# Adding the position bias of causal attention scores on TensorE instead of VectorE

## The chip, the cores and the metric

The kernel runs on one core of a Trainium2 chip, as one program. The metric is the device time of one execution in microseconds (us). The engines named below are TensorE (PE in the profile, with its weight loads as PEld), VectorE (DVE), ScalarE (ACT), GpSimd (POOL) and SyncE (SP); each runs its own queue in order and they meet at semaphores.

## What is computed

The reference is one inference step of a decoder layer: a hybrid mixer (differential attention beside a depthwise convolution), cross-attention and a gated FFN, for a prompt of 1024 tokens and for 8 sequences of 4 new tokens. The change touches the attention of the prompt alone:

```python
def diff_weights(s, bias, lam):
    """s: (B, 2, H, Tq, Tk) q.k products of both maps -> softmax1 - lam * softmax2."""
    logits = s.astype(jnp.float32) * ATT_SCALE + bias[None, None]
    p = jax.nn.softmax(logits, axis=-1)
    return p[:, 0] - lam * p[:, 1]

    def one_block(start):          # diff_attention_prompt, 128 queries at a time
        qb = lax.dynamic_slice_in_dim(q2, start, Q_BLOCK, axis=1)
        q_pos = start + jnp.arange(Q_BLOCK, dtype=jnp.int32)
        s = jnp.einsum('bqhjd,bkhjd->bjhqk', qb, k2)
        w = diff_weights(s, rel_bias(q_pos, k_pos, table), lam)
        return jnp.einsum('bhqk,bkhe->bqhe', w.astype(v.dtype), v)
```

There are 4 heads, and each has two maps of 64 channels over the same keys. The bias depends on the distance of query and key, is the same for both maps, and masks the future keys. Beyond a distance of 128 it is one value for a head, so the kernel subtracts that value everywhere and adds what is left to the last 256 keys of a query block alone (128 for the first block).

## The kernel before

The prompt's attention is cut into 32 slots: 4 heads by 8 query blocks of 128 queries, from the last block (`qb` = 7, 1024 keys) down to the first (`qb` = 0, 128 keys). `slot(h, qb)` numbers them; below, e = 7 - qb counts the slots within a head from 0 to 7. A slot runs through four engines:

- TensorE, `scores(h, qb)`, line 1608: waits until both exponentials of the slot before have read their banks (`p_done`), then writes the products of both maps to PSUM, map m in banks 2m and 2m + 1 (line 1616). The two maps use rows 0 to 63 and 64 to 127 of the array. The last product raises `qk_done`.
- VectorE, `att_slot`, line 1136: waits for `qk_done`, adds the bias tile `BIAST` in place in PSUM to the last 256 columns of both maps in one instruction (line 1144), takes the row maxima of all columns (line 1146, `negmax`), does other work (below), waits for both exponentials, and forms the weights softmax1 - lambda*softmax2 in SBUF (lines 1154 to 1160, `w_ok`).
- ScalarE, `att_exp`, line 789: one exponential for each map, from PSUM to SBUF, with the sums (`p_done`).
- TensorE again, one slot later: `turn_weights` (line 1620) waits for `w_ok` and transposes the weights by way of ScalarE's copies (`WT`), `weigh` (line 1631) multiplies them with the values, `turn_out` (line 1640) transposes the result. VectorE copies that into `QK` in `att_out` (line 1130), inside the next slot's `att_slot`.

Heads 0 and 1 and heads 2 and 3 run in different company, and the orders are written out by hand, the same for each slot.

**Heads 0 and 1** (lines 1672 to 1701 of TensorE): between the steps of a slot TensorE transposes 8 pages of cached keys (`turn_page`, line 1644, which ScalarE copies out as `KTS`) and multiplies them with the new tokens' queries (`score_pages`, line 1655; VectorE takes the result in `scores_out`, line 1170). The order within a slot is: pages 6 and 7 of the slot before, its second `score_pages`, `turn_weights` of the slot before, pages 0 to 3, `weigh`, pages 4 and 5, `turn_out`, the first `score_pages`, and then `scores` of the next slot. VectorE does `scores_out` and one tap of the convolution (`conv`, line 1110, eight instructions) between the maxima and `att_out`.

**Heads 2 and 3** (lines 1744 to 1762): `scores` of the slot, `turn_weights` of the slot before, half of the value pages (`value_pages`, line 1730), `weigh`, the other half, `turn_out`. VectorE's only extra work is a small copy, `VST` (line 1236), ahead of `att_slot`.

`BIAST` is built at the start from the bias table and lands by a DMA of GpSimd (line 540, `bias_in`); VectorE waits for it once (line 1181). `IDENT` is the 128x128 identity that every transpose uses. The semaphore `slot_v` is raised twice in a slot by VectorE, after the addition and after line 1157.

Of the kernel before, what the change touches and what calls it, by code (L numbers as in the profile page):

```python
# [23 lines left out]
ALU = mybir.AluOpType  # L24
ACT = mybir.ActivationFunctionType
AX = mybir.AxisListType
ds = bass.ds

P = 128
# [69 lines left out]
def hymba_step(nc, io):  # L99
    ctx = ExitStack()  # L100
    with ctx:
# [18 lines left out]
        QK = at("QK", [P, KT, T], F32, R2A)  # L120
# [8 lines left out]
        IDENT = at("IDENT", [P, P], F32, RC)  # L129
# [4 lines left out]
        BIAST = at("BIAST", [P, NH, 256], F32, RC + 2336)  # L134
# [86 lines left out]
        PS = ctx.enter_context(nc.psum_tensor("PS", [P, 8, 512], F32))  # L221
# [66 lines left out]
        bias_in = sem("bias_in")  # L288
# [45 lines left out]
        slot_v = sem("slot_v")  # L334
# [657 lines left out]
        def _(dve):  # L992
# [104 lines left out]
            with dve.Fori(0, CT // 2) as i:  # L1097
                for s in range(2):
# [4 lines left out]
                    a, b = ST[0], ST[1]  # L1103
# [32 lines left out]
            def att_slot(h, qb, tap=None, between=None):  # L1136
                s = slot(h, qb)
                r = qb % 2
                n = P * (qb + 1)
                near = min(n, 256)  # L1140
                dve.wait_ge(qk_done, s + 1)
                sc = PSF[:, 0:2 * TP].rearrange("p (m n) -> p m n", m=2)
                bias = BIAST[:, ds(h, 1), 256 - near:256].to_broadcast([P, 2, near])
                dve.tensor_tensor(sc[:, :, n - near:n], sc[:, :, n - near:n], bias, ALU.add).then_inc(slot_v, 1)
                dve.wait_ge(slot_v, 2 * s + 1)
                dve.tensor_reduce(NMX2[r], sc[:, :, 0:n], AX.X, ALU.max, negate=True).then_inc(negmax, 1)
                if between is not None:
                    between()
                if tap is not None:
                    conv(tap)  # L1150
                if qb < QT - 1:
                    att_out(h, qb + 1)
                dve.wait_ge(p_done, 2 * s + 2)
                dve.reciprocal(RS2[r], SUM2[r]).then_inc(rsum, 1)
                dve.wait_ge(rsum, s + 1)

                dve.scalar_tensor_tensor(out=RAT[r], in0=SUM2[r][:, 0:1], scalar=NLAM, in1=RS2[r][:, 1:2],
                                         op0=ALU.mult, op1=ALU.mult).then_inc(slot_v, 1)
                dve.wait_ge(slot_v, 2 * s + 2)
                dve.scalar_tensor_tensor(out=PB[r][:, 0, 0:n], in0=PB[r][:, 1, 0:n], scalar=RAT[r],  # L1160
                                         in1=PB[r][:, 0, 0:n], op0=ALU.mult, op1=ALU.add).then_inc(w_ok, 1)

# [32 lines left out]
            for b in range(DB):  # L1195
                for j in range(2):
                    v = SNEW[:, 32 * b:32 * b + 32].rearrange("p (h j q) -> p j h q", h=NH, j=2)[:, j, :, :]
                    x = dve.scalar_tensor_tensor(out=v, in0=v, scalar=OTHER[:, b:b + 1],
                                                 in1=NB[:, :, :].rearrange("p q h -> p h q"),
                                                 op0=ALU.add, op1=ALU.add)  # L1200
# [31 lines left out]
            with dve.Fori(2, NH) as h:  # L1232
# [13 lines left out]
                for n in range(NH):  # L1246
                    x = dve.tensor_copy(PM[:, ds(P * h - 2 * P, P)].rearrange("p (b h r) -> p b h r", b=4, h=NH)[:, :, n, :],
                                        PS[:, 6, :].rearrange("p (b c) -> p b c", b=4)
                                        [:, :, (32 + ROWS) * n:(32 + ROWS) * n + ROWS])
# [215 lines left out]
        def _(pe):  # L1465
# [53 lines left out]
            with pe.Fori(0, 2) as i:  # L1519
                pe.wait_ge(x_taken_a, 4 * i)  # L1520
                pe.wait_ge(x_taken_v, 4 * i)
                for j in range(4):
                    pe.wait_ge(x_in[j], 16 * i + 16)
                    for k in range(KT):
                        x = turn(PS[:, 2 * j + k // 4, P * (k % 4):P * (k % 4) + P], XIN[j][:, P * k:P * k + P])
# [3 lines left out]
            for k in range(KT):  # L1529
                x = turn(PS[:, 0, TS * k:TS * k + TS], XSIN[:, P * k:P * k + P])  # L1530
# [11 lines left out]
            for q in range(DS):  # L1542
                pe.matmul(PS[:, 5, NH * q:NH * q + NH], HOT[:, 384 + P * q:512 + P * q], TAB[:, :],
                          start=True, stop=True)
                pe.matmul(PS[0:TS, 5, 16 + NH * q:16 + NH * q + NH], HOT[:, 896 + TS * q:896 + TS * q + TS], TAB[:, :],
                          start=True, stop=True)
            pe.matmul(PS[:, 5, 32:33], ONES[0:1, :], LAMW[:, 5:6], start=True, stop=True).then_inc(set_pe, 1)
            pe.wait_ge(state_in, 32)
            for a in range(2):
                for c in range(CT):  # L1550
                    x = turn(PS[:, 4 - a, 120 * c:120 * c + 120], STATE[:, a, P * c:P * c + P])
# [24 lines left out]
            with pe.Fori(0, NH) as i:  # L1576
                for u in range(2):
# [3 lines left out]
                    for b in range(QT):  # L1581
                        x = turn(PS[:, 6 + b // 4, P * (b % 4):P * (b % 4) + P], ST[u][:, P * b:P * b + P])
# [6 lines left out]
            for h in range(NH):  # L1589
                turn(PS[0:TS, 6, P * h:P * h + P], QK[:, h, TP:T])  # L1590
                x = turn(PS[0:TS, 7, P * h:P * h + P], VS[:, h, :])
# [3 lines left out]
            for c in range(CT):  # L1595
                turn(PS[0:CK - 1, 6, P * c:P * c + P], GP[:, c, TP:TP + CK - 1])
                x = turn(PS[0:TS, 7, P * c:P * c + P], CNEW[:, c, :])
# [4 lines left out]
            for h in range(NH):  # L1602
                x = pe.matmul(PS[0:TS, 4, 64 * h:64 * h + 64], QK[:, h, TP:T], QB[:, :, h, :], start=True, stop=True)
# [4 lines left out]
            def scores(h, qb):  # L1608
                s = slot(h, qb)
                n = P * (qb + 1)  # L1610
                pe.wait_ge(p_done, 2 * s)
                for a in range(0, n, 512):
                    w = min(512, n - a)
                    for m in range(2):
                        rows = slice(64 * m, 64 * m + 64)
                        x = pe.matmul(PS[:, 2 * m + a // 512, 0:w], QK[rows, NH + h, P * qb:P * qb + P],  # L1616
                                      QK[rows, h, a:a + w], start=True, stop=True)
                x.then_inc(qk_done, 1)

            def turn_weights(h, qb):  # L1620
# [34 lines left out]
            def score_pages(i, e, g):  # L1655
# [11 lines left out]
                                      KTS[4 * g + b][:, P * h:P * h + P], start=(h == 0), stop=(h == NH - 1))  # L1667
                x.then_inc(s_done, 1)

            pe.sem_inc(s_done, AHEAD_S)  # L1670
            scores(0, QT - 1)
            for i in range(2):
# [34 lines left out]
            for g in range(2):  # L1707
                x = turn(PS[:, 6, P + TS * g:P + TS * g + TS], SNEW[:, P * g:P * g + P])
# [4 lines left out]
            for c in range(CT):  # L1713
                x = sum_over_channels(0, CY[:, c, :], c == 0, c == CT - 1)
# [159 lines left out]
            for b in range(DB):  # L1874
                pe.wait_ge(ck_in[b % 2], 16 * (b // 2) + 16)
                for h in range(NH):
                    n = NH * b + h
# [86 lines left out]
```

## Time and profile before

| | |
|---|---|
| median of 3 runs | 2113.44 us (2112.59 to 2114.67) |
| the profiled execution | 2116.94 us, of it 2115.4 us span of the trace |
| TensorE busy | 1872.2 us, 89% of the span; mean granted clock 0.941 |
| VectorE busy | 969.3 us, 46% |
| ScalarE busy | 500.1 us, 24% |
| heads 0 and 1 | about 335 to 513 us of the span |
| heads 2 and 3 | about 542 to 662 us of the span |

A busy share is a mean over stages. The chain of waits is read first: it goes back from the last instruction to what released it, and names the engine on which each stretch of time hung. Inside a stage, the idle time ahead of an instruction, printed in square brackets with the instruction that ended it, tells which engine came last. The granted clock (PEclk) is 1.00 at TensorE's upper level of 2.4 GHz and 0.50 at the lower one of 1.2 GHz.

### The profile page before, as it was taken

The page shows a single profiled execution, that of the slowest core. Times are in us where ns is not written, and L with a number is a line of the kernel's source. Part 1 is how long each engine was busy: PE and PEld are TensorE (multiplying, and loading weights), DVE is VectorE, ACT ScalarE, POOL GpSimd, SP SyncE. Part 2 cuts the span into 40 slices and gives each one's busy share as a digit, 9 for nine tenths or more (in the row PEclk, how much of TensorE's full clock was granted, in tenths as well). Part 3 has the DMA queues.
Part 4 walks back from the last instruction along what each step waited for, and adds up shares of the span by engine and source line. Part 5 has one row for each costly group of instructions (what it writes and reads, how often), then busy time and mean ns, then how long its engine had stood idle before and what let it go on. Part 6 is the DMA issues. An engine that isn't in the chain of part 4 may idle for free.

```text
span 2115.4 us, 33154 instructions
## 1 busy us (share of the span) xinstructions
PE 1872.2 (89%) x13009; PEld 1705.1 (81%) x13009; DVE 969.3 (46%) x1131; ACT 500.1 (24%) x762; POOL 137.0 (6%) x200
## 2 busy tenths in 40 slices
PE   6699997887777897899896996999999999999993
PEld 5699895666554796799763995999999999999992
DVE  2625677887445528532320329343223343233445
ACT  3421114665334211310431224111000100001122
POOL 0000002211121002000001002000000000000001
PEclk7899998999899898899997998999999999999995
DMA  6311116655484312401125022121111111111004
GB/s 159 123 40 60 59 60 190 213 169 161 151 284 164 122 40 66 153 20 63 36 76 203 20 55 87 40 59 40 40 52 47 40 42 58 40 40 55 30 15 164
DMA packets 133052, 187.11 MB, mean 88 GB/s; under 512 B 7912, under 2 KB 99242, under 8 KB 132454
## 3 DMA queue, kind: packets, MB, share of 16 engines
q1 hardware_dynamic: 112816, 103.96, 15.8%
q0 software_dynamic: 19312, 81.31, 11.4%
q8 instruction: 58, 0.95, 0.2%
q10 hardware_dynamic: 846, 0.73, 0.1%
q14 instruction: 20, 0.16, 0.0%
HBM read 165.65 MB, written 20.74 MB: 88 GB/s over the span
## 4 chain that ended last, share of the span: by engine, by line
PE 81%; DVE 8%; ACT 4%; issue 3%; DMA 3%; SPq 0%; POOL 0%; DVEq 0%; ACTq 0%; POOLq 0%
PE PS L1480 19%; PE PS L1481 19%; PE PS L1482 19%; PE PS L1470 7%; PE PS L1557 2%; PE PS L1636 2%; DMA bias_rows<-BVEC 2%; PE PS L1666 2%; PE PS L1870 1%; PE PS L1616 1%; PE PS L1846 1%; PE PS L1740 1%; PE PS L1830 1%; PE PS L1495 1%; PE PS L1497 1%
## 5 line engine op out<-in xcount | busy, mean ns | idle before, releaser
L1480 PE MATMUL PS<-XH,WH 128*128 128x352 f32 x1992 | 643.1, 323 | 0.0
L1481 PE MATMUL PS<-XL,WH 128*128 128x352 f32 x1992 | 638.5, 321 | 0.0
L1482 PE MATMUL PS<-XH,WL 128*128 128x352 f32 x1992 | 638.2, 320 | 0.0
L1000 DVE CAST WH<-RAW 128x1024 fp32r<-128x1024 f32 x128 | 97.2, 760 | 737.2 <-PE PS L1482 711.3
L1481 PEld LDWEIGHTS PS<-XL,WH 128*128 128x128 f32 x1992 | 374.3, 188 | 0.0
L1480 PEld LDWEIGHTS PS<-XH,WH 128*128 128x128 f32 x1992 | 373.7, 188 | 0.0
L1482 PEld LDWEIGHTS PS<-XH,WL 128*128 128x128 f32 x1992 | 373.4, 187 | 0.0
L1002 DVE TENSOR_TENSOR WL<-RAW,WH 128x1024 fp32r<-128x1024 f32 x128 | 158.9, 1242 | 4.4
L1115 DVE SCALAR_TENSOR_TENSOR CY<-GP,DW,CY 128x1024 f32<-128x1024 f32 x124 | 158.4, 1278 | 0.5 <-DVE CY L1118 0.5
L1480 PE MATMUL PS<-HH,WH 128*128 128x352 f32 x462 | 149.0, 323 | 0.0
L1481 PE MATMUL PS<-HL,WH 128*128 128x352 f32 x462 | 148.1, 321 | 0.0
L1482 PE MATMUL PS<-HH,WL 128*128 128x352 f32 x462 | 147.9, 320 | 0.0
L966 ACT ACTIVATE TA<-TA 128x1056 f32<-128x1056 f32 x22 | 23.9, 1087 | 375.0 <-DVE TA L1407 375.0
L1481 PEld LDWEIGHTS PS<-HL,WH 128*128 128x128 f32 x462 | 86.8, 188 | 0.0
L1480 PEld LDWEIGHTS PS<-HH,WH 128*128 128x128 f32 x462 | 86.7, 188 | 0.0
L1482 PEld LDWEIGHTS PS<-HH,WL 128*128 128x128 f32 x462 | 86.6, 187 | 0.0
L661 ACT ACTIVATE HH<-TA 128x1056 f32 x22 | 23.9, 1087 | 260.0 <-DVE TA L1413 260.0
L661 ACT ACTIVATE KTS<-PS 128x512 f32<-128x512 f32 x128 | 70.1, 599 | 33.6 <-PE PS L1470 33.1
L1470 PE MATMUL PS<-IDENT,PG 128*128 128x128 f32 x512 | 72.4, 286 | 5.8 <-ACT KTS L661 5.0
L1470 PEld LDWEIGHTS PS<-IDENT,PG 128*128 128x128 f32 x512 | 58.3, 145 | 19.8 <-issue 17.1
L1495 PE MATMUL PS<-XH,WH 128*128 128x352 f32 x120 | 41.9, 349 | 21.9 <-DVE XL L1053 16.3
L1557 PE MATMUL PS<-NM,ONES 128*128 128x352 f32 x96 | 36.7, 538 | 18.3 <-ACT NM L726 18.3
(299 smaller groups left out, 2403.8 us busy)
## 6 DMA issues: line engine op xcount, KB each, us to landing
PG<-in_cache_k SPq DMA_DIRECT2D x64, 256.0 KB, 3.0
PG<-in_cache_k POOLq DMA_DIRECT2D x64, 256.0 KB, 3.9
PG<-in_cache_v SPq DMA_DIRECT2D x64, 256.0 KB, 4.6
PG<-in_cache_v POOLq DMA_DIRECT2D x64, 256.0 KB, 4.9
RAW<-in_w_gate SPq DMA_DIRECT2D x22, 512.0 KB, 4.0
RAW<-in_w_up SPq DMA_DIRECT2D x22, 512.0 KB, 5.2
RAW<-in_w_in SPq DMA_DIRECT2D x20, 512.0 KB, 4.8
h_spill<-H POOLq DMA_DIRECT2D x2, 4224.0 KB, 12.9
```

Of the source, the lines that this page charges most:

```text
L661: return act.activation(dst, src, ACT.Copy, **kw)
L1000: dve.tensor_copy(WH[v % 2][:, :, :], raw).then_inc(hi_done, 1)
L1002: dve.tensor_tensor(WL[v % 2][:, :, :], raw, WH[v % 2][:, :, :].bitcast(F32), ALU.subtract)\
L1115: dve.scalar_tensor_tensor(out=CY[:, c, 0:TP], in0=GP[:, c, ds(j, TP)], scalar=w, in1=CY[:, c, 0:TP], op0=ALU.mult, op1=ALU.add).then_inc( ...
L1470: return pe.transpose(dst, src, IDENT[0:k, 0:k])
L1480: pe.matmul(out, WH[u][:, k, :], xh[:, k, cols], start=(k == 0), stop=False)
L1481: pe.matmul(out, WH[u][:, k, :], xl[:, k, cols], start=False, stop=False)
L1482: mm = pe.matmul(out, WL[u][:, k, :], xh[:, k, cols], start=False, stop=(k == kt - 1))
L1495: pe.matmul(out, WH[0][:, k, :], xh[:, k, cols], start=(n == 0), stop=False)
L1557: mm = pe.matmul(PS[:, first + c, 0:CHUNK], ONES[:, :], src[:, CHUNK * c:CHUNK * c + CHUNK], start=start, stop=stop)
L1636: x = pe.matmul(PS[:, 5, 0:P], WT[:, k, :], VTOK[:, k, P * h:P * h + P], start=(k == 0), stop=(k == qb))
L1666: x = pe.matmul(PS[32 * b:32 * b + 32, 5, c:c + P], QBS[:, b, 32 * h:32 * h + 32], KTS[4 * g + b][:, P * h:P * h + P], start=(h == 0), sto ...
```

## The change

VectorE's addition and its semaphore step go away. `scores` gets, after its products, for each of the last two blocks of 128 keys (one for `qb` = 0) and each map one product of `IDENT` with the block's 128 columns of `BIAST`, accumulated onto the same PSUM columns. `qk_done` is now raised by the last of these. TensorE waits once for the bias tile ahead of the first slot.

```diff
@@ att_slot, VectorE
                 n = P * (qb + 1)
-                near = min(n, 256)
                 dve.wait_ge(qk_done, s + 1)
                 sc = PSF[:, 0:2 * TP].rearrange("p (m n) -> p m n", m=2)
-                bias = BIAST[:, ds(h, 1), 256 - near:256].to_broadcast([P, 2, near])
-                dve.tensor_tensor(sc[:, :, n - near:n], sc[:, :, n - near:n], bias, ALU.add).then_inc(slot_v, 1)
-                dve.wait_ge(slot_v, 2 * s + 1)
                 dve.tensor_reduce(NMX2[r], sc[:, :, 0:n], AX.X, ALU.max, negate=True).then_inc(negmax, 1)
...
-                dve.wait_ge(slot_v, 2 * s + 2)
+                dve.wait_ge(slot_v, s + 1)
@@ scores, TensorE
                         x = pe.matmul(PS[:, 2 * m + a // 512, 0:w], QK[rows, NH + h, P * qb:P * qb + P],
-                                      QK[rows, h, a:a + w], start=True, stop=True)
+                                      QK[rows, h, a:a + w], start=True, stop=(qb - 1) // 4 > a // 512)
+                for k in range(max(qb - 1, 0), qb + 1):
+                    for m in range(2):
+                        c = P * (k % 4)
+                        x = pe.matmul(PS[:, 2 * m + k // 4, c:c + P], IDENT[:, :],
+                                      BIAST[:, h, P * (k - qb + 1):P * (k - qb + 1) + P], start=False, stop=(k == qb or k % 4 == 3))
                 x.then_inc(qk_done, 1)
@@ before the first slot, TensorE
+            pe.wait_ge(bias_in, 16)
             pe.sem_inc(s_done, AHEAD_S)
             scores(0, QT - 1)
```

## Rows read from the trace of the kernel before

**Rows 1.** The page: the chain that ended last, whole span, by engine

```profile
PE 81%; DVE 8%; ACT 4%; issue 3%; DMA 3%; SPq 0%; POOL 0%; DVEq 0%; ACTq 0%; POOLq 0%
```

**Rows 2.** Stretches: us, busy PE, PEld, DVE, ACT, POOL (count), PEclk, DMA, GB/s

```profile
335.00:513.00 178.00, 152.07 (x1865) 117.90 (x1864) 148.18 (x248) 109.97 (x234) 38.49 (x72) 0.96 0.66 202
542.00:662.00 120.00, 94.61 (x1360) 64.63 (x1360) 59.31 (x119) 43.46 (x106) 30.18 (x56) 0.94 0.78 264
```

**Rows 3.** The chain of waits, 362 to 372 us, a slot of head 0

```profile
by line: PE PS L1470 43.0%; PE PS L1636 15.6%; PE PS L1666 14.5%; PE PS L1616 12.8%; ACT WT L661 6.1%; ACT KTS L661 6.1%; issue 2.2%
...
366.60 1.56 PE PS L1636 x14
...
370.15 1.28 PE PS L1616 x8
371.44 0.60 PE PS L1470 x4
```

**Rows 4.** Who PE waited for, 335 to 513 us: total us, times, longest

```profile
PE PS L1666 <- ACT KTS L661: 11.8, 16, 0.7
...
PE PS L1636 <- DVE SD L1173: 0.9, 2, 0.5
...
PE PS L1470 <- DVE QK L1133: 0.5, 1, 0.5
```

**Rows 5.** The tile BIAST: count, duration ns min/median/max, first and last start us

```profile
L1144 DVE TENSOR_TENSOR PS<-PS,BIAST x32: 425/694/700, 339.5 to 655.0; 128x512 f32<-128x512 f32 x28, 128x256 f32<-128x256 f32 x4
L540 POOL DMA_DIRECT2D BIAST<-bias_rows x1: 801/801/801, 66.5 to 66.5; - x1
```

**Rows 6.** Timeline, heads 0 and 1: start us, us, instruction, [idle before, releaser]

```profile
369.95 1.02 DVE L1160 SCALAR_TENSOR_TENSOR PB<-PB,SMALL 128x768 f32<-128x768 f32 x1
371.48 0.70 DVE L1144 TENSOR_TENSOR PS<-PS,BIAST 128x512 f32<-128x512 f32 x1 [0.52 <-PE PS L1616]
374.21 0.66 PE L1470 MATMUL PS<-IDENT,PB 128*128 128x128 f32 x4
...
436.86 1.28 DVE L1160 SCALAR_TENSOR_TENSOR PB<-PB,SMALL 128x1024 f32<-128x1024 f32 x1
438.41 0.42 PEld L1470 LDWEIGHTS PS<-IDENT,PB 128*128 128x128 f32 x4 [0.20 <-DVE PB L1160]
```

**Rows 7.** Timeline: f32 products with 128x128 weights and 128 columns

```profile
354.06 1.86 PEld L1636 LDWEIGHTS PS<-VTOK,WT 128*128 128x128 f32 x16
354.17 1.95 PE L1636 MATMUL PS<-VTOK,WT 128*128 128x128 f32 x16
...
532.29 9.25 PE L1721 MATMUL PS<-DIAG,SD 128*128 128x128 f32 x64 [5.63 <-DVE DIAG L1225]
```

**Rows 8.** Heads 2 and 3: who PE waited for (first row), then timeline

```profile
PE PS L1470 <- DVE PB L1160: 10.3, 14, 1.2
...
563.88 0.66 PE L1470 MATMUL PS<-IDENT,PB 128*128 128x128 f32 x4 [0.31 <-DVE PB L1160]
596.42 0.44 PE L1470 MATMUL PS<-IDENT,PB 128*128 128x128 f32 x2 [0.91 <-DVE PB L1160]
600.98 0.33 PE L1470 MATMUL PS<-IDENT,PB 128*128 128x128 f32 x1 [1.21 <-DVE PB L1160]
622.44 0.66 PE L1470 MATMUL PS<-IDENT,PB 128*128 128x128 f32 x4 [0.30 <-DVE PB L1160]
```

**Rows 9.** Timeline: the first slot of head 2, second slots of both heads

```profile
544.41 0.70 DVE L1144 TENSOR_TENSOR PS<-PS,BIAST 128x512 f32<-128x512 f32 x1 [1.71 <-PE PS L1616]
549.82 3.35 PE L1616 MATMUL PS<-QK 64*128 64x512 f32 x8 [3.69 <-ACT PB L793]
612.37 1.77 PE L1616 MATMUL PS<-QK 64*128 64x512 f32 x8 [3.54 <-ACT PB L793]
```

**Rows 10.** Stretches around the second slots of heads 2 and 3, columns as above

```profile
549.00:559.00 10.00, 8.49 (x53) 5.17 (x54) 4.59 (x6) 2.95 (x6) 1.52 (x3) 0.50 0.53 164
608.00:613.00 5.00, 1.46 (x36) 0.96 (x30) 2.56 (x4) 2.30 (x4) 1.61 (x3) 1.00 0.61 186
```

## The prediction, made before the changed kernel was built or run

> **What bounds the kernel now.** Start at the chain that ended last: TensorE holds 81% of it, VectorE 8% [rows 1]. Moving work from VectorE to TensorE therefore looks wrong over the whole span, but the change touches two stages only, and each has to be read by itself. The stretches give the two: 178 us for heads 0 and 1, with TensorE busy 152 and VectorE 148 us, nearly level; and 120 us for heads 2 and 3, with TensorE busy 95 and VectorE 59 us [rows 2]. Equal busy shares don't say who sets the pace, so I read the chain of one slot of head 0 next. It runs TensorE, ScalarE, TensorE, with no VectorE in it at all [rows 3]. The table of waits for the whole stage says the same: TensorE waits for ScalarE's page copies 11.8 us, and for VectorE only 0.9 and 0.5 us, at the ends of heads [rows 4]. VectorE, though busy, follows: it sits idle until the scores come, [0.52 <-PE], and its weights, done at 369.95 + 1.02 = 370.97, are wanted by the transposes at 374.21, 3.2 us later [rows 6]. The tightest place is the second slot of head 1, where weights done at 438.14 release TensorE after an idle 0.20 us [rows 6].
>
> Heads 2 and 3 are different: there TensorE does wait for VectorE's weights, 10.3 us in 14 waits [rows 8]. What VectorE does just before that is line 1154 to 1160, not the addition; the addition comes behind it, while TensorE is busy with transposes and pages.
>
> **What goes.** 28 additions of about 0.70 us and 4 of 0.43 us [rows 5], some 0.03 us of handover each: 0.73 us a slot off VectorE, 32 slots, 22 us of VectorE time. It counts only where VectorE's addition is on the path. That is the first slot of head 2 and of head 3, where nothing is left to overlap: scores, addition, maxima, exponentials, next scores, one behind the other [rows 9]. In the first slots of heads 0 and 1 the exponentials wait for ScalarE's page copies anyway, and those follow TensorE's transposes. So 2 x 0.73 us are gained; the rest is gained by nobody.
>
> **What comes.** Per slot 4 products of 128 columns (2 for `qb` = 0), so 30 a head. The same shape in f32 is `weigh`, line 1636: 14 instructions, 7 products, take 1.56 us of the chain [rows 3], so 0.223 us a product of two instructions. Four make 0.89 us, two 0.45 us. The ends: the scores of `qb` = 6, 14 products of 128 columns, take 1.77 us [rows 9], 0.13 us each, but there the two maps lie on different rows of the array and run side by side, which products over all 128 rows can't; and line 1721, 64 instructions in 9.25 us, 0.29 us a product [rows 7], already holds waits for copies. I take 0.223, the same shape over all rows with both operands in SBUF as here, and allow 0.21 to 0.29 for the range.
>
> **Heads 0 and 1.** The products stand in TensorE's queue between `scores` and pages 6 and 7 of the slot. In the row, the page transposes follow the scores without a gap (370.15 + 1.28 = 371.43, then 371.44 [rows 3]), so nothing there hides them, and everything behind them, the pages, ScalarE's copies of them, the second `score_pages`, comes later by the full amount. Could a wait further on swallow it? The waits behind it are for ScalarE's copies of pages that TensorE itself delivers, so they move along; the 0.20 us of VectorE in the second slot is the only exception and is small. 60 products x 0.223 = **+13.4 us**. What is late next is the maxima: they start 0.9 us later from the scores' end instead of after 0.73 us of addition, and VectorE has the 3.2 us above. The one wait added for `bias_in` costs nothing: the tile is issued at 66.5 us [rows 5], some 270 us before the stage.
>
> **Heads 2 and 3**, slot by slot. Here the products come between `scores` and the wait for the weights, and that wait is a cover.
> - e = 0: 0.89 more on TensorE, 0.73 less on VectorE, both on the path: +0.16, twice, +0.3.
> - e = 1: `turn_weights` follows the scores directly, no cover. In head 3 +0.9. In head 2 that stretch ran at clock 0.50 [rows 10] and the scores took 3.35 us in place of 1.77 [rows 9], so +1.8. Together +2.7.
> - e = 2 to 6: the idle time ahead of `turn_weights` rises from 0.31 [rows 8] to below the 0.91 of e = 7. All 14 waits are 10.3 us; take off the two last of a head (1.21 each, no scores ahead of them) and the two of e = 7 (0.91 each), and 6.06 us are left, 3.03 for the five slots of a head. Cost 5 x 0.89 - 3.03 = 1.4 a head, +2.8.
> - e = 7: 0.45 within 0.91, nothing.
>
> Sum of both heads **+5.8 us**, and of all 13.4 + 5.8 = **+19.2 us**. On the profiled execution, 2116.94 us (a span of 2115.4 and 1.5 around it), that is 2136.1; its own time lies 3.5 us above the median of the runs, and I carry the same addition to the median: 2113.4 + 19.2 = **2132.6 us**.
>
> **A rule that asks for more.** The row shows 16 weight loads of line 1636 spanning 1.86 us while their 16 products span 1.95 us beginning 0.11 later [rows 7]: loads and products of full rows overlap almost wholly. The Trainium skill, page "TensorE: Matmul & The Clock Gate", section "Part 3: Packing small matmuls — row/col tiling", says that a weight load overlaps running products only when its row group differs. By that rule the identity's eight loads a slot, all on the same rows, would each stand bare; the row disagrees, and I follow the row. What it would make of the time is the fourth rival.
>
> **The rivals.**
> 1. The clock holds. In head 2 TensorE idled 3.69 us ahead of the second slot's scores, and the clock fell to 0.50 for ten us; in head 3 it idled 3.54 us and the clock stayed at 1.00 [rows 9, 10]. From these scores to the third slot's transposes head 2 needs 563.88 - 549.82 = 14.06 us and head 3 622.44 - 612.37 = 10.07 [rows 8, 9]: such a fall costs 4.0 us. With the products ahead of the value pages TensorE ends its work 0.9 us later and the scores come 0.16 later, so the idle time shrinks to about 2.9 us. If the clock holds in both heads, 4.0 and the extra 0.9 of e = 1 go: +14.3, 2127.7 us. For it: the shorter idle. Against: in head 2 it fell some 3 us into the idle time.
> 2. The clock falls in both heads: +24.1, 2137.5 us. Against it: the shorter idle again.
> 3. Faster: VectorE sets the pace of heads 0 and 1. It is busy 148 of 178 us [rows 2], and in the second slot TensorE did wait for it. If its chain were the last everywhere there, each slot would lose 0.73 us, 14 x 0.73 + 2 x 0.46 = 11.1, and the products would be hidden: -11.1 + 5.8 = -5.3, 2108.1 us. It decides from the point where the weights come later than the second `score_pages` ends by more than the 0.9 us that is added; that margin is the other way, 3.2 us in one slot and minus 0.2 in another, so I give it little.
> 4. Weight loads are bare: each instruction takes its load too, by rows 7 1.86 / 16 = 0.12 us more. A product then costs 0.46 and a slot 1.8: 60 x 0.46 = 27 in heads 0 and 1, and in the others 2.2 at e = 0, 5.5 at e = 1 and 12.1 at e = 2 to 6, in all +47, 2160 us. Against it: the overlap in rows 7.
> 5. TensorE's own waits in heads 0 and 1 (11.8 us for page copies and more) swallow the products: only the +5.8 are left, 2119.2, and with the clock held 2114.3, which is no change. Against it: those waits are echoes of TensorE's own delivery.
>
> **How the numbers follow.** Differences above 0.2%, 4.2 us, are what a measurement here can tell from none. Chances: the forecast 0.48, the clock holds 0.27, the clock falls twice 0.10, VectorE's pace 0.05, bare loads 0.03, swallowed 0.04, something not named 0.03. The first three lie at 2127.7, 2132.6 and 2137.5 and hold 0.85; with a product of 0.21 us the lowest falls by 1.1, and 0.29 us would lift the forecast to 2140.7 (17.4 and 9.9). So the range is 2126 to 2141. Slower by over 0.2%: the first three, the bare loads and half of the swallowed, 0.90; same 0.04; faster 0.06.
>
> **What would show it.** A right reading shows 240 new instructions on the line of the bias products, at 0.11 us each; the stage of heads 0 and 1 longer by 13 to 14 us, with VectorE's idle time longer by that and by the 11 us of additions; TensorE's waits for VectorE's weights in heads 2 and 3 nearly gone (10.3 to about 3 us). It is wrong if that first stage grows by less than 10 us: then a wait did swallow products, or VectorE did set the pace. If the stage of heads 2 and 3 grows by under 3 us, look at the clock of the second slots first.

## The result, and the profile after

The changed kernel takes 2132.09 us, the median of 5 runs (2129.2 to 2135.67), against 2113.54 us (2112.59 to 2114.67) for the kernel before in the same comparison. The ratio is 1.0083, with a 95% interval of 1.007 to 1.0097: 18.6 us slower, where 19.2 were forecast. The profiled execution of after took 2129.2 us, the lowest of its runs, while the one of before lies 3.4 us above its median; so the two traces differ by 12.3 us only, and the comparison of stages below says where the rest lies.

The page of after: the busy times with the instruction counts, then the chain that ended last by engine.

```profile
span 2127.6 us, 33563 instructions
...
PE 1890.1 (89%) x13249; PEld 1726.5 (81%) x13249; DVE 949.7 (45%) x1099; ACT 498.5 (23%) x762; POOL 137.0 (6%) x200
...
PE 82%; DVE 7%; ACT 4%; issue 3%; DMA 3%; SPq 1%; POOL 0%; DVEq 0%; ACTq 0%; POOLq 0%
```

VectorE lost its 32 additions, some 20 us of work, and TensorE gained 240 instructions, as forecast. The chain moved by one point from VectorE to TensorE [rows 1]. The page can't say more. The two stretches, with the columns of [rows 2] (us, busy PE, PEld, DVE, ACT, POOL with counts, PEclk, DMA share, GB/s), do:

```profile
334.80:526.30 191.50, 164.90 (x1984) 131.39 (x1984) 138.05 (x233) 109.65 (x234) 38.12 (x71) 0.98 0.63 188
554.80:680.20 125.40, 107.90 (x1480) 79.11 (x1480) 50.41 (x107) 43.51 (x107) 30.24 (x56) 0.95 0.76 252
```

In both, TensorE's busy time grew by about 13 us [rows 2]. VectorE's idle time in the first stretch grew from 29.8 to 53.5 us, by what the stretch grew and what VectorE lost, as forecast. To compare kernels I cut each trace at the same instructions: stage A from the first scores to the end of heads 0 and 1, stage B from the copy `SNEW` before head 2 to the new tokens' value products behind head 3. The lengths of stages are good to about 0.1 us.

| us of the profiled execution | to first scores | stage A, heads 0 and 1 | between | stage B, heads 2 and 3 | rest | span |
|---|---|---|---|---|---|---|
| before | 335.6 | 177.8 | 28.4 | 121.1 | 1452.5 | 2115.4 |
| after | 334.8 | 191.5 | 28.5 | 125.4 | 1447.4 | 2127.6 |

A became 13.7 us longer and B 4.3, together +18.0 us: B had covers, A next to none. The rest, from the cross-attention on, holds the same instructions in both and differs by 5.1 us the other way, which is why the traces differ by less than the medians. A second trace of each kernel (below) gives 1451.2 us for before and 1449.9 for after, so most of those 5.1 us belong to the single execution.

The instructions on the line of the bias products, as the tile view gives them (duration in ns, minimum/median/maximum; first and last start in us), and who waits for them:

```profile
L1617 PEld LDWEIGHTS PS<-BIAST,IDENT x240: 186/192/333, 338.6 to 671.3; 128*128 128x128 f32 x120
L1617 PE MATMUL PS<-BIAST,IDENT x240: 274/275/582, 338.6 to 671.4; 128*128 128x128 f32 x120
...
  DVE SMALL L1142: 28.8, 23
```

A record of 275 ns is not a price, since records overlap: in the next fence eight of them stand within 1.16 us. The price is read from the timeline. Here is one slot of head 0 (start us, us, instruction, [idle before, releaser]), first of before, beside [rows 3] and [rows 6]:

```profile
370.08 1.35 PE L1616 MATMUL PS<-QK 64*128 64x512 f32 x8
373.20 1.08 PE L1666 MATMUL PS<-KTS,QBS 128*32 128x128 f32 x32 [0.74 <-ACT KTS L661]
```

then of after:

```profile
372.14 1.02 DVE L1156 SCALAR_TENSOR_TENSOR PB<-PB,SMALL 128x768 f32<-128x768 f32 x1
372.28 1.35 PE L1612 MATMUL PS<-QK 64*128 64x512 f32 x8
373.56 1.16 PE L1617 MATMUL PS<-BIAST,IDENT 128*128 128x128 f32 x8
374.56 1.04 PE L1466 MATMUL PS<-IDENT,PG 128*128 128x128 f32 x8
376.33 1.08 PE L1667 MATMUL PS<-KTS,QBS 128*32 128x128 f32 x32 [0.74 <-ACT KTS L661]
377.34 0.66 PE L1466 MATMUL PS<-IDENT,PB 128*128 128x128 f32 x4
```

Scores, bias products and pages follow one another without a gap; the products hold the queue for 1.00 us (373.56 to 374.56). The idle 0.74 us ahead of `score_pages` is still there behind them. VectorE's weights are done at 372.14 + 1.02 = 373.16, and the transposes want them at 377.34: VectorE's margin grew from 3.2 to 4.2 us, and nobody uses it. Who TensorE waited for in stage A (total us, times, longest) stands as it did [rows 4], so that none of these waits paid for a product:

```profile
PE PS L1667 <- ACT KTS L661: 11.8, 16, 0.7
...
PE PS L1637 <- DVE SD L1169: 0.9, 2, 0.5
...
PE PS L1466 <- DVE QK L1133: 0.5, 1, 0.5
```

The page transposes even waited 1.0 us longer for ScalarE's copies than before (6.0 us in 17 waits; before 5.0 in 14, the same as in e1 below).

In stage B the wait for VectorE's weights fell from 10.3 us in 14 waits [rows 8] to

```profile
PE PS L1466 <- DVE PB L1156: 3.0, 4, 1.2
```

and the first, second and third scores of heads 2 and 3 of after, with the products behind them, stand so in TensorE's timeline:

```profile
555.27 1.99 PE L1612 MATMUL PS<-QK 64*128 64x512 f32 x8 [0.50 <-DVE SNEW L1225]
557.19 1.16 PE L1617 MATMUL PS<-BIAST,IDENT 128*128 128x128 f32 x8
563.06 1.77 PE L1612 MATMUL PS<-QK 64*128 64x512 f32 x8 [2.83 <-ACT PB L793]
564.77 1.16 PE L1617 MATMUL PS<-BIAST,IDENT 128*128 128x128 f32 x8
572.14 1.56 PE L1612 MATMUL PS<-QK 64*128 64x512 f32 x8 [0.18 <-ACT PB L793]
...
615.54 3.79 PE L1612 MATMUL PS<-QK 64*128 64x512 f32 x8
619.26 1.57 PE L1617 MATMUL PS<-BIAST,IDENT 128*128 128x128 f32 x8
625.54 1.99 PE L1612 MATMUL PS<-QK 64*128 64x512 f32 x8 [2.83 <-ACT PB L793]
627.46 2.07 PE L1617 MATMUL PS<-BIAST,IDENT 128*128 128x128 f32 x8
636.17 1.56 PE L1612 MATMUL PS<-QK 64*128 64x512 f32 x8 [0.18 <-ACT PB L793]
```

The idle time ahead of the second scores shrank to 2.83 us in both heads, as forecast (about 2.9). In head 2 the clock held this time (1.77 us for the scores); in head 3 it was low in the first scores (3.79 us where 1.99 is undisturbed) and again in the products of the second slot (2.07 where 1.16 is undisturbed). The stretches of these slots (the second of head 2, the first and the second of head 3; columns of [rows 2]) have granted clocks of 1.00, 0.57 and 0.66:

```profile
563.00:572.00 9.00, 8.22 (x105) 6.09 (x105) 3.90 (x5) 3.46 (x8) 2.21 (x4) 1.00 0.70 209
613.00:621.00 8.00, 7.39 (x32) 4.12 (x36) 1.30 (x8) 0.47 (x2) 1.07 (x2) 0.57 0.73 273
626.00:631.00 5.00, 4.38 (x20) 2.91 (x16) 2.96 (x3) 0.58 (x1) 0.67 (x2) 0.66 0.84 303
```

### The profile page after: what moved, and what is told of

The parts are those of the page before. It is cut to its first block, busy times and chain, and to the rows that moved or that the text cites. A ratio compares the mean times of both kernels' runs of the same rounds, so it can differ in the third digit from the quotient of the medians.

```text
span 2127.6 us, 33563 instructions
## 1 busy us (share of the span) xinstructions
PE 1890.1 (89%) x13249; PEld 1726.5 (81%) x13249; DVE 949.7 (45%) x1099; ACT 498.5 (23%) x762; POOL 137.0 (6%) x200
## 4 chain that ended last, share of the span: by engine, by line
PE 82%; DVE 7%; ACT 4%; issue 3%; DMA 3%; SPq 1%; POOL 0%; DVEq 0%; ACTq 0%; POOLq 0%
PE PS L1476 19%; PE PS L1477 19%; PE PS L1478 19%; PE PS L1466 6%; PE PS L1553 2%; PE PS L1612 2%; PE PS L1637 2%; PE PS L1617 2%; DMA bias_rows<-BVEC 2%; PE PS L1667 1%; PE PS L1872 1%; PE PS L1848 1%; PE PS L1832 1%; PE PS L1491 1%; PE PS L1493 1%
## 5 line engine op out<-in xcount | busy, mean ns | idle before, releaser
L1142 DVE TENSOR_REDUCE SMALL<-PS 128x2 f32<-128x2048 f32 (+7 forms) x32 | 43.4, 1357 | 29.0 <-PE PS L1617 28.8
```

## The experiments

Theory: the products cost their columns on TensorE's queue, in full where they stand behind no wait; VectorE's addition was beside the path except in the first slots of heads 2 and 3. Rivals: VectorE had set the pace of heads 0 and 1; the weight loads, or the number of instructions, make the price; TensorE's waits swallow the products. In the measurements below, A and B are the stages of the table above, each from one profiled execution, and each ratio is to the kernel before on the same chip, whose median stood at 2114.57 us for e1 to e4, 2113.53 for e5 to e7 and 2116.34 for e8 and e9; c1 to c3 have one time each, beside 2112.75 us.

### The addition alone

**e1_no_bias**: the kernel before without the addition, nothing in its place, so that the bias is left out.

```diff
...
-                bias = BIAST[:, ds(h, 1), 256 - near:256].to_broadcast([P, 2, near])
-                dve.tensor_tensor(sc[:, :, n - near:n], sc[:, :, n - near:n], bias, ALU.add).then_inc(slot_v, 1)
-                dve.wait_ge(slot_v, 2 * s + 1)
...
```

> The kernel before with VectorE's addition taken out and nothing in its place: the bias is left out altogether. Theory (TensorE and ScalarE set the pace, the addition lies beside them): only the two first slots of heads 2 and 3 gain, 2 x 0.73 us, so 2112.0 us, and the stage of heads 0 and 1 keeps its 177.6 us. Rival (VectorE sets the pace of heads 0 and 1): 11.1 us less there as well, about 2101 us.

Measured: 2108.75 us, ratio 0.9969 (0.9957 to 0.9981), about 3 us below the forecast. A is 177.9 (before 177.8), and no slot in it differs by more than 0.02 us; B is 117.0 (before 121.1). TensorE's waits in stage A:

```profile
PE PS L1662 <- ACT KTS L661: 11.8, 16, 0.7
PE PS L1466 <- ACT WT L661: 5.5, 8, 0.7
PE PS L1466 <- ACT KTS L661: 5.0, 14, 0.4
```

So 16 additions out of heads 0 and 1, 11 us of work on an engine busy 148 of 178 us, are worth nothing: the third rival, VectorE's pace, falls. In B the first slot of head 2 takes 6.72 us from scores to scores in place of 7.56, and the third 7.88 as before. So the addition is worth something in the first slots alone: 0.84 us in head 2 and 0.69 in head 3, where the first scores ran at a low clock in both kernels. Another 2.4 us of B's 4.1 are clock: the second slot of head 2 took 9.78 us in place of 12.19, with the low clock in both, here for a shorter time (granted clock 0.83 from 548 to 558 us; before 0.50 from 549 to 559 [rows 10]). The forecast had no such term.

### One half of the change at a time

**e2_heads01_pe** takes the products for heads 0 and 1 and keeps VectorE's addition for 2 and 3; **e3_heads23_pe** the other way round.

```diff
+                if tap is None:        # e3: is not None
...
+                    dve.tensor_tensor(sc[:, :, n - near:n], sc[:, :, n - near:n], bias, ALU.add).then_inc(bias_v, 1)
...
+                for k in range(max(qb - 1, 0), qb + 1) if h < 2 else ():      # e3: h >= 2
```

> The change in heads 0 and 1 alone; heads 2 and 3 keep VectorE's addition. Theory: nothing hides the 60 products of heads 0 and 1, so +13.4 us, 2126.9 us. Rival (VectorE's pace): the products are hidden and 11.1 us gained, 2102 us.

> The change in heads 2 and 3 alone; heads 0 and 1 keep VectorE's addition. Theory: the wait for the weights covers about 3.0 us a head, what is left over is +5.8 us, 2119.3 us, or 4 to 5 us less or more where the clock holds or falls in the second slots. Rival (no cover, every product on the path): 60 x 0.223 - 2 x 0.73 = +11.9 us, 2125.4 us.

Measured: e2 2126.36 us, ratio 1.0054 (1.004 to 1.0067), A 191.1 and B 121.1. e3 2117.75 us, ratio 1.0011 (1.0002 to 1.002), A 177.3 and B 126.0. Each half moves its own stage and leaves the other as it was, +13.3 and +4.9 us, so the stages of these two traces show no interaction. The medians are less clear: the halves are +11.8 and +3.2 us, 15.0 together, against 18.6 of the whole. The two ratios add up to 0.42 to 0.87%, the whole is 0.70 to 0.97%, so whether something is missing between them is not shown.

### Is it the place in the queue?

**e4_in_wait**: after, with the products of heads 0 and 1 moved behind pages 6 and 7, directly ahead of the second `score_pages`, the instruction that waits 0.74 us. The number of products is the same; `add_bias` is their loop, taken out of `scores`. The first slot of head 0, ahead of any page, keeps its place.

```diff
@@ heads 0 and 1, TensorE
...
                             turn_page(i, e - 1, j)
+                        add_bias(i, qb)
                         score_pages(i, e - 1, 1)
```

> The changed kernel with the products of heads 0 and 1 moved behind the transposes of pages 6 and 7, ahead of the second page scores, where TensorE waits 0.74 us for ScalarE's page copies in each of the 16 slots. Theory (what counts is whether a wait stands behind the products): 0.89 - 0.74 = 0.15 us a slot is left, about +3 in place of +13.4 us for heads 0 and 1, so some 10 us less than the changed kernel, 2122 us. Rival (the waits are echoes of TensorE's own delivery and move along wherever the products stand): 2132 us, as the changed kernel. What could spoil it: the maxima start 1.1 us later, against 3.2 us that VectorE has.

Measured: 2120.32 us, ratio 1.0026 (1.0014 to 1.0038). A is 178.9, against 191.5 of after: of 13.7 us, 12.6 are gone. The same slot as above, now pages, products, `score_pages`, and the wait of that last line in the table of waits up to 512 us of the span (in after 16 waits and 11.8 us in the stage):

```profile
373.82 1.10 PE L1466 MATMUL PS<-IDENT,PG 128*128 128x128 f32 x8
374.76 1.06 PE L1621 MATMUL PS<-BIAST,IDENT 128*128 128x128 f32 x8
375.75 1.08 PE L1671 MATMUL PS<-KTS,QBS 128*32 128x128 f32 x32
```

```profile
PE PS L1671 <- ACT KTS L661: 0.6, 2, 0.3
```

The two waits left stand behind `qb` = 0, which has half the products, and a third, of 0.74 us at the very end of the stage, has none ahead of it. The products hold the queue for 0.99 us (374.76 to 375.75), much as in after, but they lie where TensorE stood idle: ScalarE's copies of pages 6 and 7 (374.52 to 375.60) run beside them. A slot is 0.09 us longer than in before, where after's is 0.94 longer. Behind the scores, ahead of the pages, the same 0.99 us delays the pages and the copies with them, and the wait of 0.74 comes on top. The maxima come later on VectorE, and its margin of 3 us takes that: TensorE waits nowhere in the stage for VectorE's weights.

**e9_all_in_waits** does the same in heads 2 and 3 too, for `qb` 6 to 3: the products stand between the two halves of `turn_weights` (the groups of four key blocks, chosen by its new argument), where TensorE waited 0.69 us for ScalarE. In before this wait stands, in the third slot of head 2, as

```profile
565.23 0.55 PE L1470 MATMUL PS<-IDENT,PB 128*128 128x128 f32 x3 [0.69 <-ACT WT L661]
```

```diff
                     if e:
-                        turn_weights(h, qb + 1)
+                        turn_weights(h, qb + 1, (0,))
+                    if qb in (3, 4, 5, 6):
+                        add_bias(h, qb)
+                    if e:
+                        turn_weights(h, qb + 1, (1,))
```

> As the run with the products of heads 0 and 1 behind pages 6 and 7, and in heads 2 and 3 the products of the slots qb = 6 to 3 between the two halves of turn_weights, where TensorE waits 0.69 us for ScalarE's copy of the weights. Theory: 0.89 - 0.69 = 0.20 us a slot is left of the products there, so heads 2 and 3 lose 2 x (0.16 + 4 x 0.20 + 0.18) = 2.3 us against the kernel before in place of 4.3 to 5.8, some 3 us less than with heads 0 and 1 moved alone: 2117 us. Rival (the maxima and the exponentials come too late then and the next scores wait for them): no gain, 2120 us or more.

Measured: 2117.67 us, ratio 1.0009 (1.0 to 1.0018). A 179.4, B 121.4. The same 240 instructions that cost 18.6 us in one place cost about 2 in another, and the interval reaches down to no cost at all. A part of this is clock: in heads 2 and 3 the slots with the clock up in both traces (e = 2 to 6, and e = 0 of head 2) are 0.03 to 0.23 us longer each, some 0.6 a head, while the low clocks of B took less than in before. In the third slot of head 2

```profile
563.88 0.66 PE L1466 MATMUL PS<-IDENT,PB 128*128 128x128 f32 x4 [0.31 <-DVE PB L1156]
564.38 1.06 PE L1621 MATMUL PS<-BIAST,IDENT 128*128 128x128 f32 x8
565.32 0.52 PE L1466 MATMUL PS<-IDENT,PB 128*128 128x128 f32 x3
```

the wait of 0.69 us ahead of the last line is gone, the one for VectorE (0.31) is back as in [rows 8], and the slot takes 7.94 us (562.01 to 569.95) where before took 7.88 and after 8.43.

### What makes the price of a product?

**e5_wide**: after, with one product of 256 columns for each map where both blocks lie in the same PSUM bank (6 of 8 slots of a head): 144 instructions in place of 240, the same columns.

```diff
+                if qb and qb % 4:
+                    c = P * ((qb - 1) % 4)
+                    for m in range(2):
+                        x = pe.matmul(PS[:, 2 * m + qb // 4, c:c + 256], IDENT[:, :], BIAST[:, h, 0:256],
+                                      start=False, stop=True)
```

> The changed kernel with one product of 256 columns for each map in place of two of 128, wherever the last two blocks of keys lie in one PSUM bank (all slots but qb = 0 and 4): half the instructions and weight loads, the same columns. Theory (a product costs its columns, 0.223 us for 128): nothing to gain, 2132 us, the stage of heads 0 and 1 at 191 us. Rival (a product costs its instructions and weight loads): half of the cost of 12 of 16 slots back in heads 0 and 1, about -5.4, and -2 to -3 us in heads 2 and 3, 2124 us.

Measured: 2129.34 us, ratio 1.0073 (1.0059 to 1.0087); A 190.9, against 191.5 of after. The tile view:

```profile
L1617 PEld LDWEIGHTS PS<-BIAST,IDENT x96: 186/190/337, 338.4 to 664.1; 128*128 128x128 f32 x96
L1617 PE MATMUL PS<-BIAST,IDENT x96: 379/379/795, 338.4 to 664.3; 128*128 128x256 f32 x96
```

Heads 0 and 1 have 48 instructions and 48 loads fewer, and the stage is 0.6 us shorter; a second trace of after (c2 below) gave 190.8 without any edit. Slot by slot the gain is 0.03 us where half the instructions went, and none in `qb` = 4, which keeps them. Had each load of some 0.19 us stood bare, it would be 48 x 0.19 = 9 us. The price is in the columns. That the median is 2.8 us below that of after comes from B (123.0, against 125.4), where the second slot of head 3 held its clock and took 9.05 us in place of 10.63. The Trainium skill, page "TensorE: Matmul & The Clock Gate", section "Part 3: Packing small matmuls — row/col tiling", lets a load overlap products of another row group only. This case's trace doesn't agree: all loads here are of full rows and the same identity, and 48 of them are worth 0.6 us, not 9.

### What the order is worth without the change

If 0.74 us of `score_pages` (16 times in heads 0 and 1) and 0.69 us of `turn_weights` (8 times there, 8 times in heads 2 and 3) are idle TensorE time, the kernel before has them too. **e6_before_reordered** puts the second `score_pages` of heads 0 and 1 between the halves of `turn_weights`, so that each covers the other's wait; **e7_after_reordered** is the same edit on after; **e8_both_reordered** is e6 with, in heads 2 and 3, the first `value_pages` between the halves. e6 and e8 keep VectorE's addition.

```diff
@@ heads 0 and 1 (e6, e7, e8)
+                        turn_weights(i, qb + 1, (0,))
                         score_pages(i, e - 1, 1)
-                        turn_weights(i, qb + 1)
+                        turn_weights(i, qb + 1, (1,))
@@ heads 2 and 3 (e8)
                     if e:
-                        turn_weights(h, qb + 1)
+                        turn_weights(h, qb + 1, (0,))
                     value_pages(h, e, 0)
+                    if e:
+                        turn_weights(h, qb + 1, (1,))
                     if e:
                         weigh(h, qb + 1)
```

> The kernel before, in heads 0 and 1 with the second page scores moved between the two halves of turn_weights, so that TensorE's waits for the page copies (0.74 us in 14 slots) and for the copies of the weights (0.69 us in 8) are filled with each other's work. Theory: TensorE's side gives back up to 10.3 + 5.5 = 15.8 us, until VectorE's weights come last: VectorE has 1.2 us idle a slot in this stage, so about 14 x 1.0 = 14 us less, 2100 us, with TensorE now waiting for VectorE's weights. Rival (the waits only move elsewhere): 2114 us.

> The changed kernel with the same reordering of heads 0 and 1. TensorE's queue is the pace here with 13.4 us of products more, VectorE has 11 us less than in the reordered kernel before. Theory: 15.8 us less than the changed kernel, 2116 us, and no new wait for VectorE; the change then still costs, but less than the 18.6 us that it costs in the old order, because the reordered kernel before has VectorE's addition on its path. Rival (the change costs the same in either order): 18.6 us above the reordered kernel before.

> The kernel before with VectorE's addition, reordered in both stages: heads 0 and 1 as in the reordered kernel before, and in heads 2 and 3 the first half of the value pages between the two halves of turn_weights, so that TensorE's 8 waits of 0.69 us for the copy of the weights are filled. Theory: 5.5 us less than the reordered kernel before, 2098.6 us, the fastest so far. Rival (weigh then waits for the second copy and turn_out as before): 2104 us.

Measured:

| | median us | ratio to before (95%) | A | B |
|---|---|---|---|---|
| e6 | 2104.14 | 0.9963 (0.9949 to 0.9976) | 169.5 | 118.8 |
| e7 | 2123.77 | 1.005 (1.0036 to 1.0064) | 178.3 | 126.5 |
| e8 | 2097.59 | 0.9915 (0.9902 to 0.9929) | 171.1 | 111.0 |

e6 gained 8.3 us in A, less than hoped, because now VectorE comes last at some places: the slots e = 2 to 6 of both heads became 9.7 us shorter, the two second slots some 2 us longer. Its waits over stage A, and those of e7:

```profile
PE PS L1470 <- DVE PB L1160: 5.2, 6, 1.9
...
PE PS L1668 <- ACT KTS L661: 3.8, 10, 0.7
```

```profile
PE PS L1669 <- ACT KTS L661: 5.4, 14, 0.7
PE PS L1466 <- DVE PB L1156: 1.5, 2, 1.0
```

With the addition on VectorE (first fence) TensorE waits 5.2 us for its weights, with the products (second fence) 1.5 us. Nearly all of it lies in the second slots of the two heads: 1.82 and 1.95 us in e6, 0.52 and 1.01 in e7; in the old order TensorE waited there for 0.20 us at most [rows 6]. In these slots the addition is now worth what the products cost: the second slot of head 1, with the clock up in both, takes 13.10 us in e6 and in e7. In the slots e = 2 to 6 the products cost 0.94 us each, in the new order as in the old. In sum they cost 178.3 - 169.5 = 8.8 us of A in the new order, against 13.7 in the old. The gap lies in the first and second slots, and not all of it is the order: some 1.1 us is a low clock in the second slot of head 0 of e6 (14.22 us, granted clock 0.57 from 352 to 356 us), an estimate by head 1's 13.10.

The whole time doesn't show the smaller cost: e7 lies 19.6 us above e6, where the rival had 18.6, since B, which has the same instructions as in before and after, differs by 7.7 us between these two traces and by 4.3 between those. I had expected e7 at 2116, and it missed by 7.8 us: A shrank by 13.2 where 15.8 had been expected, since page waits of 5.4 us stayed, and B, which the edit doesn't touch, was 1.1 us longer than in after. The remainder I can't place; B in e7 had the low clock in the second slots of both heads and in the first of head 3.

e8 is faster than both kernels: 18.7 us below before, without moving the addition at all. The slots e = 2 to 6, with the clock up in both traces, account for 9.7 us of it in heads 0 and 1 and 5.7 in heads 2 and 3. The other 4.4 of B's 10.1 come from the first and second slots, where order and low clock can't be told apart. Its heads 0 and 1 hold the instructions of e6 and took 1.6 us longer, nearly all in the second slot of head 1.

### Do the low clocks belong to the kernel?

B holds slots in which the clock fell, in other places in other traces. So three kernels were traced a second time without any edit: **c1_before_again** is before, **c2_after_again** is after, **c3_in_wait_again** is e4.

> The kernel before, unchanged, traced a second time. Question: do the low clocks in heads 2 and 3 belong to the kernel or to the single execution? If to the kernel (theory: what TensorE did before sets it), the pattern of the first trace returns: second scores of head 2 about 3.4 us, first scores of head 3 about 3.5, second scores of head 3 undisturbed at 1.77; stage of heads 2 and 3 within 1 us of 121.1. If to the execution (rival), at least one of the three differs by over 0.5 us. Time about 2113 us by both.

> The changed kernel, traced a second time. If the low clocks belong to the kernel, the pattern returns: second scores of head 2 at 1.77 us, first scores of head 3 about 3.8, second scores of head 3 about 2.0; stage of heads 2 and 3 within 1 us of 125.4; then the change itself keeps the clock in head 2, and the clock part of the change is its doing. If to the execution, at least one differs by over 0.5 us. Time about 2132 us by both.

> The changed kernel with the products of heads 0 and 1 directly ahead of the second page product, traced a second time. Its heads 2 and 3 hold the same instructions as the changed kernel's, but its first trace had other low clocks: second scores 2.95 us in head 2, first scores 1.99 and second 2.67 in head 3. If the low clocks belong to the kernel, these return, and the order of heads 0 and 1 reaches into heads 2 and 3 by way of the clock; if to the execution, at least one differs by over 0.5 us. Time about 2120 us by both; stage of heads 0 and 1 again about 179 us.

Measured: 2117.68, 2132.98 and 2120.58 us; A 177.6, 190.8 and 179.4; B 121.7, 126.7 and 127.3. The second scores of head 2 and the first and second of head 3, in this order, first of c1 (before):

```profile
551.30 3.17 PE L1616 MATMUL PS<-QK 64*128 64x512 f32 x8 [3.69 <-ACT PB L793]
...
602.31 3.48 PE L1616 MATMUL PS<-QK 64*128 64x512 f32 x8
611.36 2.59 PE L1616 MATMUL PS<-QK 64*128 64x512 f32 x8 [3.69 <-ACT PB L793]
```

then of c2 (after):

```profile
562.85 1.77 PE L1612 MATMUL PS<-QK 64*128 64x512 f32 x8 [2.83 <-ACT PB L793]
...
615.45 3.79 PE L1612 MATMUL PS<-QK 64*128 64x512 f32 x8
625.30 2.14 PE L1612 MATMUL PS<-QK 64*128 64x512 f32 x8 [2.83 <-ACT PB L793]
```

and of c3 (e4):

```profile
552.02 2.78 PE L1612 MATMUL PS<-QK 64*128 64x512 f32 x8 [2.83 <-ACT PB L793]
...
606.17 3.79 PE L1612 MATMUL PS<-QK 64*128 64x512 f32 x8
616.12 2.04 PE L1612 MATMUL PS<-QK 64*128 64x512 f32 x8 [2.83 <-ACT PB L793]
```

Neither theory holds alone. Head 2 repeats itself: before fell both times (3.35 and 3.17 us), after held both times (1.77), e4 fell both times (2.95 and 2.78). Head 3 doesn't: before had 1.77 in its second scores and now 2.59, e4 had 1.99 in its first and now 3.79. Only after came back in all three places; its B is 1.3 us above the first trace's by what follows the last scores of head 3 (10.99 us, against 9.74).

## Why the prediction came out right

Point by point, by its own steps.

**The price.** Forecast 0.223 us a product, measured 13.7 / 60 = 0.228 over stage A, and 0.94 / 4 = 0.235 in the slots e = 1 to 6 of both heads, which all grew by 0.93 to 0.94 us. The slot shown holds the queue for 1.00 us with four, of which 0.93 arrive at the transposes (377.34 - 372.28 = 5.06, before 374.21 - 370.08 = 4.13). The chosen row, the same shape read off the chain, was the right one; of its bounds, 0.21 and 0.29, the true value lies near the lower.

**Heads 0 and 1.** Forecast +13.4, measured +13.7, and e2 alone +13.3. The reason given was the right one too: nothing between the scores and the pages hides the products, and the waits behind move along. e4 is its proof from the other side. One slot is an exception that the forecast did not have: in the first of head 1 TensorE waits for the exponentials, 1.34 us where the clock was up (c1, e3 and e6), and this wait swallows the products; the slot takes 13.60 us without them and 13.70 with them (e7). The fifth rival (waits swallow the products) thus had a true mechanism at the wrong place: the wait swallows what stands directly ahead of it, behind whatever feeds it, and not what delays the feeder.

**Heads 2 and 3.** Forecast +5.8, measured +4.3. The steps from scores to scores, from the starts in TensorE's timeline of the two traces:

| slot e | 0 | 1 | 2 | 3 | 4 | 5 | 6 | 7 to the next mark |
|---|---|---|---|---|---|---|---|---|
| head 2 before | 7.56 | 12.19 | 7.88 | 7.36 | 6.97 | 5.63 | 5.16 | 8.31 |
| head 2 after | 7.79 | 9.08 | 8.43 | 7.78 | 7.20 | 5.74 | 5.19 | 9.06 |
| head 3 before | 9.05 | 8.21 | 7.86 | 7.37 | 6.97 | 5.63 | 5.16 | 9.32 |
| head 3 after | 10.00 | 10.63 | 8.43 | 7.78 | 7.20 | 5.74 | 5.19 | 9.7 |

Where the clock was up in both traces the forecast holds to a tenth: e = 0 of head 2 +0.23 (forecast 0.16), e = 2 to 6 +1.34 and +1.35 (forecast 1.4, with the cover growing and the cost shrinking from slot to slot as the rows of waits said), and e = 7 nothing as far as the last transposes (5.97 us from the scores before, 5.98 after). For e = 1, head 2 of after against head 3 of before, both undisturbed, gives 9.08 - 8.21 = +0.87 (forecast 0.9). This makes 2 x (0.23 + 0.87 + 1.345) = 4.9 us.

**The clock.** Here the step failed. The forecast kept before's fall in head 2, made the products there cost double, and left head 3 alone: +2.7 for e = 1. Head 2 held its clock and its second slot became 3.1 us shorter; that of head 3 became 2.4 longer. Against the undisturbed steps (7.56 and 8.21 before, 7.79 and 9.08 after) before lost 3.98 in head 2 and 1.49 at the start of head 3, together 5.5; after lost 0.75 ahead of head 3, 2.21 and 1.55 in its first slots and 0.4 at the end, together 4.9; and 4.9 - 0.6 = 4.3 us is the stage. Undisturbed, B would thus be 115.6 us before and 120.5 after, and the second traces (121.7 and 126.7) lost 6.1 and 6.2. These two kernels differ in where the clock falls, which came back in head 2, and not in what it costs in all. The first rival, that the clock holds, was right for head 2 and its 4.0 us, but head 3 gave them back; it had taken head 3 for safe because it was undisturbed in one trace. That the loss in head 3 made up for the gain in head 2, and left the sum within 1.5 us of the forecast for B, is luck.

**Weight loads** stayed hidden (e5), and **VectorE's pace** was not the bound (e1), so the fourth and the third rival fall with runs of their own. The second rival, a fall in the second slots of both heads (+24.1), didn't come, since head 2 held.

**The median.** The sum was carried from the profiled execution to the median unchanged. That held to 0.6 us (18.6 against 18.0 in A and B), though the two profiled executions themselves differ by 12.3: before's lie above its other runs (2116.94 and 2117.68 us, against 2112.59 to 2114.67 in the first comparison), after's first below. Part of that is the 5.1 us of the rest of the kernel, which a second pair of traces brings down to 1.2. What moves it is open.

## What to carry to other kernels

Here, work given to the engine whose own queue is the chain cost its full duration, however busy the relieved engine looked: before moving an operation, look for the time between its result and the next use of it (3.2 us here), since an engine with that margin has nothing to give. Then the place in the queue decides more than the amount: put the new work directly ahead of an instruction that waits, behind the one that feeds that wait, and it lies in the idle time (13.7 us became 1.1), while ahead of the feeder it adds to it. And idle time that comes back slot by slot is worth filling with what is there already: the reorder without any new work gave 18.7 us, where dropping the addition altogether (e1) gave 5.8.

## What the runs showed of the hardware

The low granted clock in heads 2 and 3 (0.50 to 0.66 in the stretches shown) is not told by the length of the idle time ahead. With 3.5 to 3.7 us idle ahead of the second slot's scores (before, c1, e2, e6, e8: ten slots) they ran undisturbed at 1.77 us in two and took 2.59 to 3.36 in eight; with 2.83 us (after, c2, e1, e3, e4, c3, e5, e7, e9: eighteen slots) they were undisturbed in six and took 1.99 to 3.36 in twelve. Head 2 followed the kernel in every trace. Where heads 0 and 1 kept their order, it held with products in heads 2 and 3 (after, c2, e3, e5) and fell without (before, c1, e1, e2); where that order was changed (e4, c3, e6 to e9) it fell with or without. In head 3 all fourteen traces have lengthened scores in the first slot or the second. What starts a fall is open. Two traces of one kernel differ by up to 2.5 us in B (e4 and c3: 124.8 and 127.3), so a stage with such slots in it is compared slot by slot, undisturbed with undisturbed.

The products accumulate onto columns that other products had written, at 0.235 us for 128 columns. `weigh`, whose products accumulate too, all but the first of a slot, took 0.223; no run here has the same product without accumulation. And one product of 256 columns in place of two of 128 left the stage the same to 0.6 us (e5), though the records differ (379 ns for one, 275 for each of the two): the price went by the columns.
